# x in 32 tiles of 128 tokens through four buffers, instead of 16 pieces of 256 through two

## What was changed

x is cut into 32 tiles of 128 tokens (130 where the own queries with their halo begin), also in device memory, and goes through four buffers of 1 MB that take the place of two of 2 MB. SyncE issues the load of tile n when tile n-4 has been normalised. The contiguous run that a load writes in SBUF is 128 f32 for most tiles, in place of 256. Squares are taken in two parts of 8 chunks instead of four parts of 4. The units of head 0 get new loop numbers, the order at the end is K7, V7, z7, and the stage has 39 loops instead of 20. SyncE's wait for the first cast of a weight ahead of its loop 4 is gone; the other weight loads stand at new numbers.

```diff
@@ -89,10 +89,16 @@
     _last[b] = _i
 UDONE = lambda p, kind, idx: UNO[(p, kind, idx)] + 1
 LASTU = [max(i for i, u in enumerate(UNITS) if u[0] == p) + 1 for p in range(NH)]
-PRO = {2: ['K0'], 3: ['V0', 'z0'], 4: ['Q0', 'K1'], 5: ['V1', 'z1'], 6: ['K2'], 7: ['V2', 'z2'], 8: ['Q1', 'K3'], 9: ['V3', 'z3'],
-       10: ['K4'], 11: ['V4', 'z4'], 12: ['Q2', 'K5'], 13: ['V5', 'z5'], 14: ['K6'], 15: ['V6', 'z6'], 16: ['z7', 'Q3', 'K7'],
-       17: ['V7'], 18: ['C0', 'G0'], 19: ['E0', 'T0', 'T1']}
-NPRO = 20
+
+NT = 32
+PRO = {NT + 5: ['C0', 'G0'], NT + 6: ['E0', 'T0', 'T1']}
+for _g in range(8):
+    PRO[4 * _g + 5] = ['K%d' % _g]
+    PRO[4 * _g + 6] = ['V%d' % _g]
+    PRO[4 * _g + 7] = ['z%d' % _g]
+    if _g % 2 == 0:
+        PRO[4 * _g + 8] = ['Q%d' % (_g // 2)]
+NPRO = NT + 7
 ROPE_PRO = {r: next(n for n in PRO if kind + str(i) in PRO[n]) for r, (kind, i) in enumerate(ROPE)}
 
 
@@ -245,10 +251,10 @@
     kT, V, qT, maskT = [kT0, kT1], [V0_, V1_], [q0, q1], [m0, m1]
 
 
-    xt = [over("xt%d" % i, [128, KC, SQ], F32, aQ1 + 16512 * i) for i in range(2)]
-    rs = [over("rs%d" % i, [128, SQ], F32, aQ1 + 33024 + 1056 * i) for i in range(2)]
-    assert aQ1 + 33024 + 2112 <= aEnd
-    sq = [over("sq%d" % i, [128, 4, SQ], BF16, aK2 + 2080 * i) for i in range(2)]
+    xt = [over("xt%d" % i, [128, KC, 130], F32, aQ1 + 8320 * i) for i in range(4)]
+    rs = [over("rs%d" % i, [128, 130], F32, aQ1 + 33280 + 544 * i) for i in range(2)]
+    assert aQ1 + 33280 + 1088 <= aEnd
+    sq = [over("sq%d" % i, [128, 8, 130], BF16, aK2 + 2080 * i) for i in range(2)]
     wzf = over("wzf", [128, KC, 8], F32, aEnd)
     spz = over("spz", [128, 8, 32], F32, aK2); Tb = over("Tb", [128, 2, 128], F32, aK2 + 1024); Es = over("Es", [128, 8, 32], F32, aK2 + 2048)
 
@@ -300,7 +306,7 @@
     gain = lambda k, c: gains[:, k, c:c + 1]
     G_ATTN, G_MEM, G_X, G_FFN, G_FIN = range(5)
 
-    xcol = lambda n: (1026 * (n // 4) + (0 if n % 4 == 0 else SQ + 256 * (n % 4 - 1)), SQ if n % 4 == 0 else 256)
+    xcol = lambda n: (1026 * (n // 8) + (0 if n % 8 == 0 else 2 + 128 * (n % 8)), 130 if n % 8 == 0 else 128)
     kcol = lambda g: 1026 * (g // 2) + 2 + 512 * (g % 2)
     vcol = lambda kt: 1026 * (kt // 8) + 2 + 128 * (kt % 8)
     RN = lambda p, r: 12 * MI[p] + r
@@ -334,12 +340,12 @@
 
 
     def sp_x(n):
-        if n >= 2:
-            sp.wait_ge(s_xn, n - 1)
-        if n % 4 == 0:
-            sp.dma_start(out=xt[n % 2][:], in_=xo_d[n // 4].rearrange("p (k c) -> p k c", k=KC)).then_inc(s_xt[n % 2], 16)
+        if n >= 4:
+            sp.wait_ge(s_xn, n - 3)
+        if n % 8 == 0:
+            sp.dma_start(out=xt[n % 4][:], in_=xo_d[n // 8].rearrange("p (k c) -> p k c", k=KC)).then_inc(s_xt[n % 4], 16)
         else:
-            sp.dma_start(out=xt[n % 2][:, :, 0:256], in_=xr_d[3 * (n // 4) + n % 4 - 1].rearrange("p (k c) -> p k c", k=KC)).then_inc(s_xt[n % 2], 16)
+            sp.dma_start(out=xt[n % 4][:, :, 0:128], in_=xr_d[7 * (n // 8) + n % 8 - 1].rearrange("p (k c) -> p k c", k=KC)).then_inc(s_xt[n % 4], 16)
 
     def sp_stage(u):
         i = STGNO[u]
@@ -396,20 +402,18 @@
         sp_cs(0, 0)
         sp_cs(0, 1)
         for n in range(2, NPRO):
-            if n < 16:
+            if n < NT:
                 sp_x(n)
-            if n == 2:
+            if n == 4:
                 sp_stage(('w', 0, 2))
-            if n == 3:
+            if n == 6:
                 sp_stage(('w', 0, 1))
-            if n == 5:
+            if n == 10:
                 sp_stage(('w', 1, 1))
-            if n == 4:
-                sp.wait_ge(s_wc, 1)
             for r in range(2, 12):
                 if ROPE_PRO[r - 2] + 2 == n:
                     sp_cs(0, r)
-        sp.wait_ge(s_xn, 16)
+        sp.wait_ge(s_xn, NT)
         for t_, d_ in [(esel, esel_d)]:
             sp.dma_start(out=t_[:], in_=d_).then_inc(s_const2, 16)
         sp.wait_ge(s_z, 8)
@@ -756,14 +760,14 @@
     def pe_before():
         pe.wait_ge(s_const, 16 * 13)
         for n in range(NPRO):
-            if n < 16:
+            if n < NT:
                 w = xcol(n)[1]
                 if n >= 2:
                     pe.wait_ge(s_ln, n - 1)
-                for q in range(4):
-                    pe.wait_ge(s_sq, 4 * n + q + 1)
-                    for k in range(4):
-                        ins = pe.matmul(ps[:, 2 + n % 2, 0:w], lhsT=onesb[:], rhs=sq[q % 2][:, k, 0:w], start=(q + k == 0), stop=(q + k == 6))
+                for q in range(2):
+                    pe.wait_ge(s_sq, 2 * n + q + 1)
+                    for k in range(8):
+                        ins = pe.matmul(ps[:, 2 + n % 2, 0:w], lhsT=onesb[:], rhs=sq[q][:, k, 0:w], start=(q + k == 0), stop=(q + k == 8))
                     ins.then_inc(s_sum, 1)
             for u in PRO.get(n - 1, []):
                 if u[0] in 'KQ':
@@ -771,11 +775,11 @@
             for u in PRO.get(n, []):
                 kind, i = u[0], int(u[1])
                 if kind == 'K':
-                    pe.wait_ge(s_xn, 2 * i + 2)
+                    pe.wait_ge(s_xn, 4 * i + 4)
                 if kind == 'z':
                     if i == 0:
                         pe.wait_ge(s_eps, 2)
-                    pe.wait_ge(s_xn, 2 * i + 2)
+                    pe.wait_ge(s_xn, 4 * i + 4)
                     for t in range(4 * i, 4 * i + 4):
                         for kc in range(KC):
                             ins = pe.matmul(ps[:, 7, 8 * t:8 * t + 8], lhsT=xnT[:, kc, vcol(t):vcol(t) + 128], rhs=wzb[:, kc, :], start=(kc == 0), stop=(kc == KC - 1))
@@ -1006,14 +1010,14 @@
 
     def act_square(n, q):
         w = xcol(n)[1]
-        act.wait_ge(s_xt[n % 2], 16 * (n // 2 + 1))
-        if 4 * n + q >= 2:
-            act.wait_ge(s_sum, 4 * n + q - 1)
-        act.activation(out=sq[q % 2][:, :, 0:w], in_=xt[n % 2][:, 4 * q:4 * q + 4, 0:w], func=AF.Square).then_inc(s_sq, 1)
+        act.wait_ge(s_xt[n % 4], 16 * (n // 4 + 1))
+        if n:
+            act.wait_ge(s_sum, 2 * n + q - 1)
+        act.activation(out=sq[q][:, :, 0:w], in_=xt[n % 4][:, 8 * q:8 * q + 8, 0:w], func=AF.Square).then_inc(s_sq, 1)
 
     def act_rstd(n):
         w = xcol(n)[1]
-        act.wait_ge(s_sum, 4 * n + 4)
+        act.wait_ge(s_sum, 2 * n + 2)
         if n >= 2:
             act.wait_ge(s_xn, n - 1)
         act.activation(out=rs[n % 2][:, 0:w], in_=ps[:, 2 + n % 2, 0:w], func=AF.Ln, scale=1.0 / D, bias=epsc[:]).then_inc(s_ln, 1)
@@ -1023,14 +1027,13 @@
     def act_before():
         act.wait_ge(s_eps, 1)
         for n in range(NPRO + 1):
-            if n < 16:
+            if n < NT:
                 act_square(n, 0)
-            if 1 <= n <= 16:
+            if 1 <= n <= NT:
                 act_rstd(n - 1)
-            if n < 16:
-                for q in range(1, 4):
-                    act_square(n, q)
-            if n == 18:
+            if n < NT:
+                act_square(n, 1)
+            if n == NT + 5:
                 act.wait_ge(s_zb, 1)
                 act.activation(out=spz[:], in_=spz[:], func=AF.Exp, scale=-1.0).then_inc(s_ze, 1)
                 act.wait_ge(s_ze, 1)
@@ -1258,28 +1261,28 @@
         c0, w = xcol(n)
         dve.wait_ge(s_rs, n + 1)
         for kc in range(KC):
-            ins = dve.scalar_tensor_tensor(out=xnT[:, kc, c0:c0 + w], in0=xt[n % 2][:, kc, 0:w], scalar=gain(G_ATTN, kc), in1=rs[n % 2][:, 0:w], op0=ALU.mult, op1=ALU.mult)
+            ins = dve.scalar_tensor_tensor(out=xnT[:, kc, c0:c0 + w], in0=xt[n % 4][:, kc, 0:w], scalar=gain(G_ATTN, kc), in1=rs[n % 2][:, 0:w], op0=ALU.mult, op1=ALU.mult)
         ins.then_inc(s_xn, 1)
 
     def dve_before():
         dve.wait_ge(s_const, 16 * 13)
         dve.memset(maskv[:], 0.0)
         for n in range(1, NPRO + 1):
-            if n <= 16:
+            if n <= NT:
                 dve_norm(n - 1)
             for u in PRO.get(n - 1, []):
                 if u[0] in 'KQ':
                     dve_rope(0, ROPE.index((u[0], int(u[1]))))
-            if n == 17:
+            if n == NT + 4:
                 dve.wait_ge(s_z, 8)
                 dve.wait_ge(s_sum, 64)
                 dve.tensor_tensor(out=spz[:].rearrange("p h k -> p k h"), in0=ps[:, 7, 0:256].rearrange("p (k h) -> p k h", h=8),
                                   in1=bfr[:].unsqueeze(1).to_broadcast([128, 32, 8]), op=ALU.add).then_inc(s_zb, 1)
-            if n == 18:
+            if n == NT + 5:
                 dve.wait_ge(s_cum, 1)
                 dve.tensor_copy(out=flat(Tb[:]), in_=ps[:, 7, 0:256]).then_inc(s_Tb, 1)
                 dve_choose(0)
-            if n == 19:
+            if n == NT + 6:
                 dve.wait_ge(s_E, 1)
                 dve.tensor_copy(out=flat(Es[:]), in_=ps[:, 6, 256:512]).then_inc(s_Es, 1)
                 dve.wait_ge(s_Es, 1)
@@ -1432,8 +1435,9 @@
         if t0:
             own[s, :, 0:2] = xT[:, t0 - 2:t0]
             qpos[s, 0:2] = [t0 - 2, t0 - 1]
-    xo = np.stack([_parts(own[s], KC) for s in range(4)])
```

(12 more changed lines are left out.)

## What the kernel has to compute

```python
xn = rmsnorm(x, attn_norm_g)
qa, ka, va, qf, kf, vf, zf = split(xn @ w_in)
o_moba = moba_attention(rope(qa), rope(ka), va)        # 8 heads, top 3 blocks of 256 and the own one
log_f  = log_sigmoid(zf + b_f)
o_fox  = forgetting_attention(qf, kf, vf, log_f)       # 8 heads, causal, with forget gates
h = x + concat(o_moba, o_fox) @ w_o
h = h + cross_attention(rmsnorm(h, xattn_norm_g), rmsnorm(mem, mem_norm_g), w_cq, w_ckv, w_co)
h = h + conv_ffn(rmsnorm(h, ffn_norm_g), w_up, conv_w, conv_b, w_down)
return rmsnorm(h, final_norm_g)
```

## Where the time went without the edit

| | |
|---|---|
| median of 3 runs | 3051.43 us (3047.73 to 3517.71) |
| the profiled execution's own time | 3049.76 us |
| its span, slowest core (core 6) | 3048.7 us; all cores 3032.2 to 3048.7 us |
| TensorE matmul busy over the span | 2784.2 us (91%) |
| VectorE, ScalarE, GpSimd busy | 35%, 38%, 18% |
| mean granted TensorE clock, core 6 | 0.955 of full |
| last norm of x ends (295.65 + 6.43) | 302.1 us |
| first scores of the attention start | 328.23 us |
| 200 to 240 us: TensorE, VectorE, ScalarE busy of 40 us | 26.05, 18.87, 11.83 |
| 200 to 240 us: granted clock, DMA share, GB/s | 0.67, 0.35, 120 |
| 360 to 400 us: TensorE busy, granted clock | 40.00 of 40, 1.00 |
| x loads, landed with | 16 of 2048 or 2064 KB, 9.7 and 8.9 us median |

### One profiled run, no edit

The page is one execution under the profiler, slowest core; times in us unless marked ns, Lnnn a source line. Parts: engine busy times, 40 slices in busy tenths (PEclk is TensorE's granted clock), DMA queues, the critical chain, the costliest instruction groups (busy, mean ns, idle before and its releaser), DMA issues.

```text
span 3048.7 us, 63870 instructions; the slowest of 8 cores (3032.2 to 3048.7 us)
## 1 busy us (share of the span) xinstructions
PE 2784.2 (91%) x25228; PEld 2076.3 (68%) x25228; DVE 1067.8 (35%) x1888; ACT 1164.3 (38%) x1938; POOL 535.6 (18%) x343
## 2 busy tenths in 40 slices
PE   3555899999999999999999996989999999999995
PEld 1333677777777777777777774657888888864442
DVE  3444333321111111112333331136776767740003
ACT  2223233334545444454433342444444444431111
POOL 0111211110000110001111112755111111112221
PEclk7766899999999999999999998999999999999998
DMA  5443223211212221113222236434644444445553
GB/s 168 149 149 114 90 81 102 60 63 59 72 47 73 74 65 39 32 33 97 84 96 70 80 95 224 164 122 139 210 153 151 148 154 143 153 177 174 182 180 130
DMA packets 101251, 350.29 MB, mean 115 GB/s; under 512 B 9056, under 2 KB 51040, under 8 KB 77920
## 3 DMA queue, kind: packets, MB, share of 16 engines
q1 hardware_dynamic: 100960, 346.20, 33.8%
HBM read 325.10 MB, written 21.07 MB: 114 GB/s over the span
## 4 chain that ended last, share of the span: by engine, by line
PE 83%; DMA 7%; DVE 6%; issue 2%; ACT 2%; SPq 0%; POOL 0%; DVEq 0%; ACTq 0%; POOLq 0%
PE ps L939 21%; PE ps L625 17%; PE ps L634 13%; PE ps L955 10%; PE ps L750 4%; PE ps L753 4%; PE ps L727 4%; DMA sb_xt<-xr 4%; PE ps L866 3%; DVE sb_xnT L1261 3%; PE ps L729 2%; DMA mixT_d<-sb_mixo 2%; PE ps L828 1%; DMA sb_xt<-xo 1%; PE ps L846 1%
## 5 line engine op out<-in xcount | busy, mean ns | idle before, releaser
L634 PE MATMUL ps<-sb_wv,sb_xnT 128*128 128x128 bf16 x8192 | 507.9, 221 | 0.0
L625 PE MATMUL ps<-sb_xnT,sb_wk 128*128 128x512 bf16 x2048 | 491.5, 384 | 11.5 <-DVE sb_xnT L1261 11.5
L634 PEld LDWEIGHTS ps<-sb_wv,sb_xnT 128*128 128x128 bf16 x8192 | 488.5, 99 | 13.9 <-issue 1.9
L625 PEld LDWEIGHTS ps<-sb_xnT,sb_wk 128*128 128x128 bf16 x2048 | 200.7, 98 | 212.4 <-issue 25.8
L999 ACT ACTIVATE sb_P<-ps 128x516 bf16<-128x516 f32 x320 | 192.0, 600 | 318.9 <-PE ps L729 293.1
L955 PE MATMUL ps<-sb_aT,sb_wd 128*128 128x512 bf16 x1408 | 304.1, 379 | 0.0
L1143 ACT ACTIVATE sb_y<-sb_t,sb_convb,sb_convw 128x512 f32<-128x512 f32 x176 | 143.2, 814 | 360.7 <-DVE sb_t L1375 360.5
L727 PE MATMUL ps<-sb_q,sb_kT 128*128 128x258 bf16 x1280 | 277.6, 273 | 1.0 <-DVE sb_m L1217 1.0
L750 PE MATMUL ps<-sb_P,sb_V 128*128 128x258 bf16 (+1 forms) x1280 | 243.8, 272 | 35.2 <-DVE sb_P L1232 16.5
L955 PEld LDWEIGHTS ps<-sb_aT,sb_wd 128*128 128x128 bf16 x1408 | 137.7, 98 | 165.9
L520 POOL TENSOR_TENSOR sb_cs<-sb_kbf,sb_cs 128x512 f32<-128x512 bf16 (+1 forms) x96 | 111.4, 1161 | 748.7 <-ACT sb_kbf L973 742.1
(11 more groups left out here) (153 smaller groups left out, 3722.9 us busy)
## 6 DMA issues: line engine op xcount, KB each, us to landing
sb_ws<-wup SPq DMA_DIRECT2D x88, 1024.0 KB, 4.9
sb_stage<-wh SPq DMA_DIRECT2D x48, 1024.0 KB, 5.1
sb_ws<-wdn SPq DMA_DIRECT2D x64, 704.0 KB, 6.7
sb_cs<-csk SPq DMA_DIRECT2D x64, 512.0 KB, 3.7
sb_xt<-xr SPq DMA_DIRECT2D x12, 2048.0 KB, 9.7
sb_ws<-wo SPq DMA_DIRECT2D x16, 1024.0 KB, 4.9
sb_xt<-xo SPq DMA_DIRECT2D x4, 2064.0 KB, 8.9
sb_cs<-csq SPq DMA_DIRECT2D x32, 258.0 KB, 3.5
```

What stands on the lines that cost most here:

```text
L625: ins = pe.matmul(ps[:, BANK[i], 0:n], lhsT=w[:, kc, :], rhs=xnT[:, kc, c0:c0 + n], start=(kc == 0), stop=(kc == KC - 1))
L634: ins = pe.matmul(ps[:, BANK[i], 128 * t:128 * t + 128], lhsT=xnT[:, kc, c0:c0 + 128], rhs=wvv[:, kc, :], start=(kc == 0), stop=(kc == KC ...
```

## Measured

Change in run time: -2.6%.

The kernel after the change takes 2968.86 us (median of 4 runs, 2968.39 to 2970.01), against 3050.98 us for the kernel before. The ratio is 0.9735, with a 95% interval of 0.9716 to 0.9754, so 82.1 us are gained.

A forecast was written before the change was run, and what follows sets the result against it. With four buffers the slowest resource bounds the first stage, taken as 6.2 us a tile: 32 x 6.2 = 198 us after about 20 us, last norm near 218 instead of 302.1 us; 3051 - 84 = about 2965 us, range 2930 to 3000.

The forecast's parts named there:

- The main cause: First stage: a closed loop through two buffers, transfer, square and rstd, and norm in series, 17.85 us for 256 tokens.
- The gain: Whole kernel: 84 us less, from 3051 to about 2965 us; chance 0.84 of being faster by over 2%.
- The cost of a tile on VectorE: Norm in the first stage: some 0.27 us per 128-wide instruction, 4.3 us a tile, 5 with rope.
- contention with GpSimd: VectorE's norm in the first stage: contention raises its cost, a mean of 500 ns against 403.
- The pace: First stage with four buffers: the slowest resource sets the pace, taken as 6.2 us a tile.
- the transfers at 5.5 us with the tables: Loads in the first stage: about 5 us a tile, 5.5 us with rope tables.
- TensorE at 7 us: TensorE in the first stage: about 14 us for 256 tokens at the low clock.
- The rope waits: SyncE in the first stage: 12 waits for a rope also hold back the next x load, some 3 us each at worst.
- The tail: After the last norm: keeps its length, or gains a microsecond or two.
- The way to be slower: First stage: 1 MB loads take 9.6 us, rope waits in series, 20 us longer, 3071 us; 0.03 slower by over 2%.
- the premise of 512 bytes: Loads of x: a packet is now 512 bytes, and packets rather than bytes might set the rate.

## Afterwards

### Why the prediction was right

**The main cause.** The first stage was a closed loop: the rstd of a piece stood behind the first square of the next piece, so its norm waited for the next load to land, and the load after that waited for this norm. Each turn of 17.9 us held 9.2 to 9.6 us of transfer, 1.8 us of square and rstd and 6.4 us of norm, one after the other. The change opens it by depth of prefetch; all else in it, taken together, loses time where the depth is missing. With all of the change but two buffers in place of four, the kernel took 3164.3 us, 3.7% more than the kernel before; with three buffers 2997.2 us; with four 2968.9 us. And the kernel before, with only the rstd moved to its own piece, so that a norm no longer waits for the next load, took 2977.3 us with its two large buffers, 74 us less. Both edits together, four buffers and the rstd at its own tile, were not tried; nor were the smaller tiles and the new places of the weight loads, each without the other.

**The gain.** It was forecast as 84 us and measured as 82.1. The last norm was put at 218 us and ended at 222.2 us, against 302.1 us before; the first norm at about 20 us, and it started at 19.93 us. Up to the first scores of the attention 84.6 us were gained: 7.4 us ahead of the first norm, 72.5 us between the first norm and the end of the last, and 4.7 us behind that. The start does not hang on depth: with two buffers of the small tiles it was at 21.8 us, against 27.29 us before the change, as the second load, for which the first norm waits, lands sooner.

**The cost of a tile on VectorE.** It was put at 0.27 us for 128 columns and 4.3 us a norm, and the trace shows 4.30 us. The working was less exact than that: its 0.15 us fixed and 1.03 ns an element give 0.28 us and 4.5 us. And what it took for contention with GpSimd, a mean of 500 ns for a norm instruction of 256 columns against 403, is mostly the overlap of neighbours: 192 of them kept VectorE busy for 81.4 us, 424 ns each.

**The pace.** It was taken as 6.2 us a tile and came out as (222.2 - 19.9) / 32 = 6.3 us, but the figure does not follow from its parts, and that it fell so close is partly luck. The slowest resource was to set the pace. The parts were VectorE at 5 us with rope, the transfers at 5.5 us with the tables, and TensorE at 7 us (14 for 256 tokens at the low clock). By that rule TensorE would have put the last norm at 20 + 32 x 7 = 244 us and the kernel near 2991 us. With the loads of the rope tables put two loops later in SyncE's program the tile took (187.2 - 21.5) / 32 = 5.2 us, below both. Transfers ran at 239 to 247 GB/s there, and TensorE was granted 0.86 of its full clock, in place of 0.67 before the change (200 to 240 us), so it was not at the low clock throughout, as the 7 us had it. Both of these terms were mis-sized, too high. The bound under the pace was VectorE, busy for 37.3 to 38.7 of 40 us in that run, near the 5 us it had been given.

**The rope waits.** They were said to hold back the next x load by some 3 us each at worst, 12 times. There are 10 in the stage, as the first two tables are loaded without one. SyncE stood 91.1 us at them in all, and up to 12.3 us at one, so 3 us was no worst case. But much of that would have been spent at the wait for a free buffer, which rose from 47.7 to 84.4 us when the tables were moved. Moving them two loops later gave 32 us, 3.2 us each. As a mean the size was right, and with the tables moved the tile went from 6.3 to 5.2 us. So 6.2 us is about the bound of VectorE with the rope waits on top, and not the slowest resource alone.

**The tail.** It was to keep its length or gain a microsecond or two. From the last norm to the first scores it went from 26.1 us to 21.4 us, shorter by 4.7 us, and the span afterwards gave about as much back (80.7 us against 84.6 us).

**The way to be slower.** It was 3071 us, if a load of 128 tokens, cut into packets of 512 bytes, took as long as one of 256. The figure does not follow from its terms: 20 + 32 x 9.6 us ends the last norm 25 us later than before, not 20, with the rope waits still to come. And the premise of 512 bytes failed. In the first 240 us the kernel before moved 22,936 packets, 20,748 of them under 2 KB, and the kernel after 9,666, of which 3,115 are under 2 KB and 4,641 are of 8 KB or more; 32 loads with one packet for each of 128 partitions would be 4,096 of these. Where loads follow one another singly, with two buffers, 1 MB landed in 6.2 us, not in the 9.6 us of 2 MB. What did make small tiles slower there was the closed loop, 12.5 us for 128 tokens against 17.85 for 256.

### What to carry to other kernels

Before making tiles smaller or buffers more, follow one turn of the load, compute, free, load loop in the chain of waits, and ask at each step whether it waits for data it needs or only for its place in an engine's program: here one pair of ScalarE instructions placed a piece later cost 74 us. Smaller tiles alone shortened the closed loop here from 17.85 to 12.5 us and doubled the number of its turns, as half the bytes took 6.2 us to land in place of 9.6 and half the columns 4.3 us to norm in place of 6.4. When a queue issues loads of two kinds in one order, a deeper prefetch of one kind is worth only as much as the waits of the other leave: put the waits that come late in that program where their event is already past.

### What the runs showed of the hardware that was not expected

**Packets grew as the runs got shorter.** A load whose run in SBUF is 256 f32 in a row of 258 went as packets of about 1 KB, and one of 128 f32 in a row of 130 as packets of 8 KB. This is the DMA view of the kernels before and after, 0 to 240 us:

```profile
DMA packets 22936, 36.11 MB, mean 150 GB/s; under 512 B 1776, under 2 KB 20748, under 8 KB 21900
```

```profile
DMA packets 9666, 45.42 MB, mean 189 GB/s; under 512 B 2219, under 2 KB 3115, under 8 KB 5025
```

Why the second is cut otherwise, no run here shows.

**GpSimd's product took 0.69 to 5.97 us for the same work.** The cos part of one rope on 258 columns took 0.69 us with two buffers, 3.3 to 3.7 us in the kernel after the change, and 5.24 and 5.97 us with the later tables, where VectorE is busy for over nine tenths (timeline of GpSimd, with two buffers and with the later tables):

```profile
126.49 0.69 POOL L524 TENSOR_TENSOR sb_cs<-sb_kbf,sb_cs 128x258 f32<-128x258 bf16 x1 [35.88 <-ACT sb_kbf L977]
```

```profile
105.47 5.24 POOL L524 TENSOR_TENSOR sb_cs<-sb_kbf,sb_cs 128x258 f32<-128x258 bf16 x1 [9.59 <-ACT sb_kbf L977]
...
145.35 5.97 POOL L524 TENSOR_TENSOR sb_cs<-sb_kbf,sb_cs 128x258 f32<-128x258 bf16 x1 [8.85 <-ACT sb_kbf L977]
```

The mean load of VectorE does not decide it. In the kernel before, in the stretch where VectorE is busy for 18.87 of 40 us, a product on 512 columns took 3.67 us, against 1.16 us at the shortest. And the one of 0.69 us fell into a norm too, here in the chain of waits with two buffers:

```profile
125.23 2.28 DVE sb_xnT L1264 x7
```

One instruction of that norm took 0.77 us, where their median is 0.35 us. So there VectorE waited for GpSimd, and where the product took 5 us GpSimd waited while VectorE went on.

The Trainium skill (SBUF — State Buffer, "SBUF: two separate sides") states that VectorE and GpSimd share one pair of ports, that whoever starts first locks it for a whole instruction while the other fully blocks, and that a VectorE instruction with two inputs in SBUF takes it against a GpSimd one that reads SBUF. The norm is such an instruction, with `xt` and `rs` in SBUF, and the 0.77 us of the one that met GpSimd's 0.69 us agree with it. A lock of one instruction is not enough for the long ones: 5.97 less 0.69 us is the time of some 20 norm instructions at 0.27 us. Why GpSimd got no turn between them was not tried here.
